# Prompt attention with two heads at a time on halves of TensorE, and probabilities kept twice

## What was changed

Heads go in pairs (c, with its two heads g2 = 0 and 1). The score products of the two heads alternate instruction by instruction on the two halves of TensorE's rows (contraction over partitions 0 to 63 and 64 to 127) and write different banks; one semaphore step stands for the pair. The value products load 64 columns each, head 0 to the left and head 1 to the right half of TensorE's columns, so that both write one bank, on partitions 0 to 63 and 64 to 127; VectorE gates and adds 128 partitions for a pair in four operations in place of five operations of 64 partitions for each head. Probabilities and statistics have four places (two pairs) in place of two; turned probabilities too, in memory of the query weights that are no longer used. TensorE's order becomes: scores of pair c+1, turn both heads of c, values of pair c-1. ScalarE's exponentials run two heads ahead of the copies, and VectorE divides head h before it masks head h+2.

```diff
@@ -2270,14 +2270,18 @@
 
     assert NP // HD <= TOP and NP <= 512
     with Scope(nc, "prm") as s:
-        A, B = s.sb("p_late", [P, 2, 512]), s.sb("p_early", [P, 2, 288])
-        st = s.sb("stats", [P, 2, 4, 6])
-        pt, ptc = s.sb("p_t", [P, 2, 6, P]), s.sb("p_cmp_t", [NSUB_P, 2, 2 * P])
+        A, B = s.sb("p_late", [P, 2, 2, 512]), s.sb("p_early", [P, 2, 2, 288])
+        st = s.sb("stats", [P, 2, 2, 4, 6])
+        free = K.wq[:, :, :, :].rearrange("p k j n -> p (k j n)")
+        pt = free[:, 0:24 * P].rearrange("p (x g k q) -> p x g k q", x=2, g=2, k=6)
+        ptc = free[0:NSUB_P, 24 * P:32 * P].rearrange("p (x g q) -> p x g q", x=2, g=2)
         tmp = s.sb("gated", [P, 3, NP])
-        bank = [s.bank(f"b{i}") for i in range(8)]
+        sa, sb, turn_bank = ([s.bank(f"{n}{i}") for i in range(2)] for n in ("late", "early", "turned"))
+        o, oc = s.bank("o"), s.bank("o_cmp")
         sc, nm, ex, pn, pmm, pev, pv, oev, dstep = (s.sem(n) for n in (
-            "scores", "max_ready", "exps", "p_normed", "p_turned", "p_copied", "pv", "o_done", "dve_step"))
+            "scores", "max_ready", "exps", "p_normed", "p_turned", "p_copied", "pv", "o_read", "dve_step"))
         cache = io["cache_slc_kv"].rearrange("n (q s) x g d -> (n q) (s x g d)", s=SUB)
+        half = lambda g2: slice(HD * g2, HD * g2 + HD)
         with nc.Block() as block:
             @block.gpsimd
             def _(pool):
@@ -2287,80 +2291,92 @@
 
             @block.tensor
             def _(pe):
-                def scores(h):
+                def scores(c):
+                    gp = c // 4
+                    if c:
+                        pe.wait_ge(nm, 2 * c)
+                    for br in range(2):
+                        for g2 in range(2):
+                            nc.tensor.matmul(sa[g2][:, 256 * br:256 * br + 256], Q.q[half(g2), c, P:NP],
+                                             K.kt[half(g2), 2 * br + gp, 0:NP], start=True, stop=True)
+                        for g2 in range(2):
+                            nc.tensor.matmul(sb[g2][:, P * br:P * br + P], Q.q[half(g2), c, 0:P],
+                                             K.kt[half(g2), 2 * br + gp, 0:P], start=True, stop=True)
+                    for x in range(2):
+                        for g2 in range(2):
+                            last = nc.tensor.matmul(sb[g2][:, 256 + 16 * x:272 + 16 * x], Q.q[half(g2), c, P * x:P * x + P],
+                                                    K.kc[half(g2), NB, gp, 0:NSUB_P], start=True, stop=True)
+                    last.then_inc(sc, 1)
+
+                def turn(h):
                     c, g2 = divmod(h, 2)
-                    gp, f = c // 4, slice(HD * g2, HD * g2 + HD)
-                    if h >= 2:
-                        pe.wait_ge(nm, h - 1)
-                    a, b = bank[2 * g2], bank[2 * g2 + 1]
-                    q0, q1 = Q.q[f, c, 0:P], Q.q[f, c, P:NP]
-                    for br in range(2):
-                        nc.tensor.matmul(a[:, 256 * br:256 * br + 256], q1, K.kt[f, 2 * br + gp, 0:NP], start=True, stop=True)
-                        nc.tensor.matmul(b[:, P * br:P * br + P], q0, K.kt[f, 2 * br + gp, 0:P], start=True, stop=True)
-                    for x, q in enumerate((q0, q1)):
-                        last = nc.tensor.matmul(b[:, 256 + 16 * x:272 + 16 * x], q, K.kc[f, NB, gp, 0:NSUB_P], start=True, stop=True)
-                    last.then_inc(sc, 1)
-
-                def turn(h):
-                    g2 = h % 2
+                    a, b = A[:, c % 2, g2], B[:, c % 2, g2]
                     pe.wait_ge(pn, h + 1)
                     if h:
                         pe.wait_ge(pev, h)
                     for k in range(4):
-                        nc.tensor.transpose(bank[4][:, P * k:P * k + P], A[:, g2, P * k:P * k + P], G.ident[:, :])
+                        nc.tensor.transpose(turn_bank[0][:, P * k:P * k + P], a[:, P * k:P * k + P], G.ident[:, :])
                     for k in range(2):
-                        nc.tensor.transpose(bank[5][:, P * k:P * k + P], B[:, g2, P * k:P * k + P], G.ident[:, :])
+                        nc.tensor.transpose(turn_bank[1][:, P * k:P * k + P], b[:, P * k:P * k + P], G.ident[:, :])
                     for x in range(2):
-                        last = nc.tensor.transpose(bank[5][0:NSUB_P, 256 + P * x:384 + P * x],
-                                                   B[:, g2, 256 + 16 * x:272 + 16 * x], G.ident[:, :])
+                        last = nc.tensor.transpose(turn_bank[1][0:NSUB_P, 256 + P * x:384 + P * x],
+                                                   b[:, 256 + 16 * x:272 + 16 * x], G.ident[:, :])
                     last.then_inc(pmm, 1)
 
-                def values(h):
-                    pe.wait_ge(pev, h + 1)
-                    if h:
-                        pe.wait_ge(oev, h)
-                    gp = h // 8
-                    col, o = slice(P * gp, P * gp + P), bank[6]
+                def values(c):
+                    gp, x = c // 4, c % 2
+                    pe.wait_ge(pev, 2 * c + 2)
+                    if c:
+                        pe.wait_ge(oev, c)
+                    col = lambda g2: slice(P * gp + HD * g2, P * gp + HD * g2 + HD)
                     for br in range(2):
-                        nc.tensor.matmul(o[:, 256 * br:256 * br + P], K.vn[:, 0, br, col], pt[:, h % 2, 4 + br, :], start=True, stop=True)
+                        for g2 in range(2):
+                            nc.tensor.matmul(o[half(g2), 256 * br:256 * br + P], K.vn[:, 0, br, col(g2)], pt[:, x, g2, 4 + br, :],
+                                             start=True, stop=True)
                         for k in range(2):
-                            nc.tensor.matmul(o[:, 256 * br + P:256 * br + 256], K.vn[:, k, br, col], pt[:, h % 2, 2 * br + k, :],
-                                             start=(k == 0), stop=(k == 1))
-                    nc.tensor.matmul(bank[7][:, 0:NP], K.vc[0:NCMP_P, NB, col], ptc[0:NCMP_P, h % 2, :], start=True, stop=True).then_inc(pv, 1)
-
+                            for g2 in range(2):
+                                nc.tensor.matmul(o[half(g2), 256 * br + P:256 * br + 256], K.vn[:, k, br, col(g2)],
+                                                 pt[:, x, g2, 2 * br + k, :], start=(k == 0), stop=(k == 1))
+                    for g2 in range(2):
+                        last = nc.tensor.matmul(oc[half(g2), 0:NP], K.vc[0:NCMP_P, NB, col(g2)], ptc[0:NCMP_P, x, g2, :],
+                                                start=True, stop=True)
+                    last.then_inc(pv, 1)
 
                 scores(0)
-                scores(1)
-                for h in range(NH):
-                    turn(h)
-                    if h + 2 < NH:
-                        scores(h + 2)
-                    values(h)
+                for c in range(DC):
+                    if c + 1 < DC:
+                        scores(c + 1)
+                    turn(2 * c)
+                    turn(2 * c + 1)
+                    if c:
+                        values(c - 1)
+                values(DC - 1)
 
             @block.scalar
             def _(act):
+                def exps(h):
+                    c, g2 = divmod(h, 2)
+                    a, b, t = A[:, c % 2, g2], B[:, c % 2, g2], st[:, c % 2, g2]
+                    act.wait_ge(nm, h + 1)
+                    parts = [(a[:, 0:256], 0), (a[:, 256:512], 1), (b[:, 0:P], 2), (b[:, P:256], 3), (b[:, 256:272], 4), (b[:, 272:288], 5)]
+                    for ap, k in parts:
+                        last = nc.scalar.activation(ap, ap, ACT.Exp, scale=SCALE, bias=t[:, 1, k:k + 1], accum_out=t[:, 2, k:k + 1])
+                    last.then_inc(ex, 1)
+
                 def copies(h):
+                    c, g2 = divmod(h, 2)
                     act.wait_ge(pmm, h + 1)
-                    if h >= 2:
-                        act.wait_ge(pv, h - 1)
-                    nc.scalar.copy(pt[:, h % 2, 0:4].rearrange("p k q -> p (k q)"), bank[4][:, :])
-                    nc.scalar.copy(pt[:, h % 2, 4:6].rearrange("p k q -> p (k q)"), bank[5][:, 0:256])
-                    nc.scalar.copy(ptc[:, h % 2, :], bank[5][0:NSUB_P, 256:512]).then_inc(pev, 1)
-
-                def exps(h):
-                    g2 = h % 2
-                    act.wait_ge(nm, h + 1)
-                    parts = [(A[:, g2, 0:256], 0), (A[:, g2, 256:512], 1), (B[:, g2, 0:P], 2), (B[:, g2, P:256], 3),
-                             (B[:, g2, 256:272], 4), (B[:, g2, 272:288], 5)]
-                    for ap, k in parts:
-                        last = nc.scalar.activation(ap, ap, ACT.Exp, scale=SCALE, bias=st[:, g2, 1, k:k + 1],
-                                                    accum_out=st[:, g2, 2, k:k + 1])
-                    last.then_inc(ex, 1)
+                    if c >= 2:
+                        act.wait_ge(pv, c - 1)
```

(104 more changed lines are left out.)

## What the kernel has to compute

```python
def masked_softmax(s, mask):
    s = jnp.where(mask, s.astype(jnp.float32), -jnp.inf)
    m = jnp.max(s, -1, keepdims=True)
    m = jnp.where(jnp.isfinite(m), m, 0.0)
    e = jnp.exp(s - m)
    return e / jnp.maximum(jnp.sum(e, -1, keepdims=True), 1e-30)
...
    s = jnp.einsum('qgid,ngd->qgin', qg, kc) * ATTN_SCALE
    c_end = jnp.arange(n_cmp) * CMP_STRIDE + CMP_BLOCK - 1
    p = masked_softmax(s, (c_end[None, :] <= q_pos[:, None])[:, None, None, :])
    o_cmp = jnp.einsum('qgin,ngd->qgid', p.astype(vc.dtype), vc)
...
    s2 = jnp.einsum('qgid,qgnkd->qgink', qg, kv[..., 0, :]) * ATTN_SCALE
    p2 = masked_softmax(s2.reshape(Q, N_KV_HEADS, HEADS_PER_KV, n_sel * SLC_BLOCK), mask)
...
    o_slc = jnp.einsum('qgim,qgmd->qgid', p2.astype(v_sel.dtype), v_sel)
...
    s = jnp.einsum('bqgid,bkgd->bqgik', qg, k) * ATTN_SCALE
    p = masked_softmax(s, mask[None, :, None, None, :])
    o = jnp.einsum('bqgik,bkgd->bqgid', p.astype(v.dtype), v)
...
    o = (gates[..., 0, :, None] * o_cmp.astype(f32) + gates[..., 1, :, None] * o_slc.astype(f32)
         + gates[..., 2, :, None] * o_win.astype(f32)).astype(w_o.dtype)
```

## The kernel as it stood

| what | us |
|---|---|
| median of three runs | 2467.23 |
| time of the profiled execution | 2467.69 |
| its span in the profile | 2465.9 |
| the prompt attention: first score product to last output | 1283.07 to 1414.23 |
| in its stretch of 60 us from 1290: PE, VectorE, ScalarE busy | 47.15, 42.44, 29.95 |
| in its stretch of 60 us from 1350: PE, VectorE, ScalarE busy | 49.86, 42.82, 25.92 |
| granted clock of TensorE, 1284 to 1308, in 8 us windows | 0.50 in each |
| the same, 1316 to 1356 | 1.00 in each |
| the same, 1356 to 1372 | 0.50 in each |
| the same, 1380 to 1396 | 1.00 in each |

### Its profile

One profiled execution on the slowest core, in us unless ns is written; L12 is line 12 of the kernel. 1 busy time (PEld: TensorE's weight loads), 2 busy tenths in 40 slices (PEclk: granted clock), 3 DMA queues, 4 the chain that ended last, 5 costly groups with the idle time before them and its releaser, 6 DMA issues. The chain is left out here.

```text
span 2465.9 us, 30100 instructions
## 1 busy us (share of the span) xinstructions
PE 2117.2 (86%) x11680; PEld 1718.7 (70%) x11681; DVE 1511.9 (61%) x2134; ACT 1101.7 (45%) x1672; POOL 74.7 (3%) x110
## 2 busy tenths in 40 slices
PE   6975788756999886998978888659999999999997
PEld 4753678754999764555766666547888888888886
DVE  4124799853444214775127655148888988888885
ACT  3113122211333114775134344036777767777773
POOL 4000000000000000000010000000000000000000
PEclk8986798858999997998858799869999999999999
DMA  5100100022543437431111085469999999999992
GB/s 196 69 0 9 39 1 1 1 109 69 171 167 142 138 148 255 178 163 18 29 58 80 9 325 214 89 216 337 357 355 364 360 355 367 355 358 366 354 357 87
DMA packets 291220, 448.00 MB, mean 182 GB/s; under 512 B 41880, under 2 KB 254088, under 8 KB 288626
## 3 DMA queue, kind: packets, MB, share of 16 engines
q1 hardware_dynamic: 287324, 374.61, 45.1%
q0 software_dynamic: 3456, 71.30, 7.0%
q10 hardware_dynamic: 294, 0.11, 0.0%
HBM read 438.53 MB, written 14.85 MB: 184 GB/s over the span
## 5 line engine op out<-in xcount | busy, mean ns | idle before, releaser
L2834 DVE TENSOR_TENSOR moe.w_gate_up_lo<-mw.raw,moe.w_gate_up_hi 128x2048 fp32r<-128x2048 f32 x176 | 402.8, 2289 | 87.5 <-ACT moe.w_gate_up_hi L2777 86.9
L2777 ACT CAST moe.w_gate_up_hi<-mw.raw 128x2048 fp32r<-128x2048 f32 x176 | 337.8, 1920 | 115.5 <-PE moe.b L1121 111.1
L1119 PE MATMUL moe.b<-moe.w_gate_up_hi,moe.x_block_hi 128*128 128x512 f32 x704 | 284.1, 404 | 1.4 <-DVE moe.x_block_lo L2834 1.4
L1121 PE MATMUL moe.b<-moe.w_gate_up_hi,moe.x_block_lo 128*128 128x512 f32 x704 | 276.3, 392 | 0.0
L1120 PE MATMUL moe.b<-moe.w_gate_up_lo,moe.x_block_hi 128*128 128x512 f32 x704 | 275.6, 391 | 0.0
L2834 DVE TENSOR_TENSOR moe.w_down_lo<-mw.raw,moe.w_down_hi 128x2048 fp32r<-128x2048 f32 x88 | 201.3, 2287 | 14.6 <-ACT moe.w_down_hi L2783 14.5
L2783 ACT CAST moe.w_down_hi<-mw.raw 128x2048 fp32r<-128x2048 f32 x88 | 168.3, 1913 | 47.5 <-PE moe.b L1121 46.1
L1534 DVE COPY cmp.rows_t<-cmp.b 64x256 f32<-64x256 f32 (+1 forms) x288 | 114.1, 396 | 72.7 <-PE cmp.b L1501 69.2
L1119 PEld LDWEIGHTS moe.b<-moe.w_gate_up_hi,moe.x_block_hi 128*128 128x128 f32 x704 | 133.1, 189 | 29.7 <-DVE moe.x_block_lo L2834 1.8
L1120 PEld LDWEIGHTS moe.b<-moe.w_gate_up_lo,moe.x_block_hi 128*128 128x128 f32 x704 | 133.2, 189 | 28.0
L1121 PEld LDWEIGHTS moe.b<-moe.w_gate_up_hi,moe.x_block_lo 128*128 128x128 f32 x704 | 132.9, 189 | 28.4
(11 more groups left out here) (579 smaller groups left out, 4049.5 us busy)
## 6 DMA issues: line engine op xcount, KB each, us to landing
mw.raw<-in_moe_w_gate SPq DMA_DIRECT2D x176, 512.0 KB, 6.0
mw.raw<-in_moe_w_up SPq DMA_DIRECT2D x176, 512.0 KB, 8.1
mw.raw<-in_moe_w_down SPq DMA_DIRECT2D x176, 512.0 KB, 6.8
rin.w_rkv<-in_rw_w_rkv SPq DMA_DIRECT2D x3, 4096.0 KB, 17.8
ffn.w<-in_ffn_w_gate SPq DMA_DIRECT2D x11, 1024.0 KB, 5.1
ffn.w<-in_ffn_w_up SPq DMA_DIRECT2D x11, 1024.0 KB, 7.4
ffn.w<-in_ffn_w_down SPq DMA_DIRECT2D x10, 1024.0 KB, 6.1
out_win_kv_sample<-in_state_win_kv SPq DMA_DIRECT2D x1, 8128.0 KB
```

Source lines behind the costliest of these rows:

```text
L1119: nc.tensor.matmul(out, w_hi, x_hi, start=start, stop=False)
L1121: return nc.tensor.matmul(out, w_lo, x_hi, start=False, stop=stop)
L2777: nc.scalar.copy(wgu_hi[:, h % 3], raw_gu(t, x)).then_inc(gu_high, 1)
L2834: return nc.vector.tensor_tensor(out, x, high, ALU.subtract)
```

## Forecast, written ahead of the run

The prediction took a ring of engines as the bound, closing over a pair at 13.1 us (15.8 at half clock). Stage about 119 us against 131, 12 less, one given back: 2456 us, range 2440 to 2471.

## Measured

The edit hardly moved the run time (-0.35%).

With the change the kernel takes 2461.19 us (median of 9 runs, 2456.1 to 2463.32) beside 2468.22 us before (median of 9 runs in the same comparison, 2463.2 to 2475.08): ratio 0.9965, 95% interval 0.9951 to 0.9978. It is 7 us, or 0.35%, faster.

What follows compares the result with a forecast made beforehand.

Steps and rivals of the forecast that it cites:

- the first two pairs and the end: Start and tail of the prompt attention: first two pairs cheaper, no separate size; included in 106 us full clock, 127 half.
- the ring: Prompt attention, per pair: mask, exponentials, copies, second head's turn, values, outputs and division; 13.1 us full clock, 15.8 half.
- Halves of TensorE overlap: Prompt attention's scores and values: two heads' products run together, halving TensorE's time; elsewhere 16 instructions of 512 columns took 1.92 us.
- bad case of 2487 us: Prompt attention: halves not overlapping add 2.2 us (4 at half clock) per ring; half clock throughout; chance of slower 0.17.
- Scores leave the ring: Prompt attention: TensorE's scores no longer sit in the old loop of engines, where VectorE idled 1.04 us for them.
- Mostly half clock: Prompt attention: TensorE about three quarters busy at half clock, where the stage begins; stage about 119 us, 12 less.
- half-clock pair, put at over 20 us: Old kernel's prompt attention, two heads at half clock: TensorE's 5.1 us of work a head, doubled, made over 20.
- The next stage gave back: Stage after the prompt attention: its colder start returns one of the 12 us gained.

## Review

### Why the prediction was right, and which of its terms was mis-sized

The prediction was 2456 us, 11 less than before, with 2440 to 2471 as its range; the kernel took 2461.19, 7 less.

**The main cause.** The change freed TensorE, but put each pair of heads into a new ring over all engines that takes 14.7 us, a little longer than the 13.9 that two heads took before where TensorE was not the limit. So the prompt attention became only 5.25 us shorter, 131.16 to 125.91. Cut at the first masks of the third and the eighth pair, before and after (the second list begins with the first mask of the second pair):

```profile
1315.33 0.69 DVE L2376 TENSOR_TENSOR prm.p_late<-prm.b,cp.mask_a 128x512 f32<-128x512 f32 x1 [1.04 <-PE prm.b L2301]
...
1390.75 0.69 DVE L2376 TENSOR_TENSOR prm.p_late<-prm.b,cp.mask_a 128x512 f32<-128x512 f32 x1 [1.04 <-PE prm.b L2301]
```

```profile
1292.85 0.69 DVE L2393 TENSOR_TENSOR prm.p_late<-prm.late,cp.mask_a 128x512 f32<-128x512 f32 x1 [1.93 <-PE prm.early L2307]
...
1304.38 0.69 DVE L2393 TENSOR_TENSOR prm.p_late<-prm.late,cp.mask_a 128x512 f32<-128x512 f32 x1 [3.90 <-PE prm.early L2307]
...
1377.77 0.68 DVE L2393 TENSOR_TENSOR prm.p_late<-prm.late,cp.mask_a 128x512 f32<-128x512 f32 x1
```

The five inner pairs took 75.4 us before and 73.4 after, 2.0 less. Before, two heads took 13.9 us where TensorE's granted clock was full (two rounds of 6.95) and 19.0 where it was half (two of 9.5), since there TensorE was busy without a gap. With the change an inner pair takes 14.2 to 15.3 us, at mean granted clocks from 0.76 down to 0.57. One of the five old pairs ran at half clock and was 4.3 us dearer than now; the other four took 14.1 us in the mean and were 0.6 cheaper than now. So in the inner pairs the change gained only where TensorE had been the limit, though it took 31.8 us of busy time from TensorE and 15.9 from VectorE over the stage. The other 3.2 us came from the first two pairs and the end together, 55.7 to 52.5; there two of the old rounds ran at half clock (9.44 and 9.50 us).

**What holds a pair at 14.7 us** is a ring: mask, exponentials, copies of the first head, turn of the second, values, outputs, division. The prediction forecast this ring at 13.1 us on full and 15.8 on half clock, and the measured pairs lie between. It was right, and a run shows the ring to be the cause: with the copies put ahead of the next exponentials on ScalarE, TensorE's wait for copies fell from 33.4 to 1.3 us, an inner pair from 14.7 to 12.8, the stage from 125.9 to 112.5, and the ratio to the kernel before from 0.9965 to 0.9914, with the same products at the same mean clock of 0.67. The order of one engine's stream held back more than the whole measured gain.

**Halves of TensorE overlap.** The prediction took this from another stage, where eight products on separate columns overlapped. It was right: the first score products of two heads now pass in 0.53 us, one head's before in 0.54. The Trainium skill, "TensorE: Matmul & The Clock Gate", Part 3 ("Packing small matmuls — row/col tiling"), says that products on separate tiles of the array run concurrently; the trace agrees with these two numbers. The overlap is needed: with the values issued head by head, so that the two halves did not work at the same time, the kernel was 0.19% slower than before the change (1.0019), with the scores issued so not measurably faster (0.9990, interval 0.9973 to 1.0006). For halves that do not overlap the prediction put 2.2 us more into each ring, and with values head by head an inner pair did take 2.2 us more. Its bad case of 2487 us does not follow from its sum, though: 4 us more in each of eight pairs at half clock gives about 2495, in the five inner pairs 2483.

**Scores leave the ring.** This held at the full clock only. With scores issued head by head, four inner pairs whose scores ran at full clock took 14.2 to 15.1 us, as with the change, but one whose scores ran at half clock took 18.0, and the first two pairs 31.7 us for 23.6.

**The second copy of the probabilities** had no term of its own in the prediction. With one copy in place of two the kernel is slower than before the change (1.0023): the second mask of a pair then waits 4.20 us for the second turn.

**Mostly half clock.** The forecast held: the granted clock had a mean of 0.67, which with two levels is half clock for two thirds of the stage (0.79 before). In one inner pair of the changed kernel the first turn ran at full clock (0.66 us for four instructions), TensorE idled 4.78 us, and the second turn ran at half (1.09).

**The term that was mis-sized** is the first two pairs and the end. The prediction put the stage at 119 us; with five inner pairs at the measured 14.7 (73.4 us), that leaves 45.6 for the rest, ten less than the 55.7 before. It measured 52.5: 23.6 to the third pair's first mask (32.3 before) and 29.0 from the eighth's (23.5 before). The lower clock alone doesn't make up for it: the prediction's own stage at half clock throughout, 127 us with pairs of 15.8, leaves 48. The two parts belong together, since masks now run further ahead of outputs: at the eighth pair's first mask the outputs of six heads are still to come, before those of four. At the start, at half clock, the masks of the second and third pair waited 1.93 and 3.90 us for scores. At the end VectorE waits for values 5.64 us, as in the inner pairs (4.6 to 5.6), and then, with no head left to mask, 6.83 and 1.46 us:

```profile
1389.57 0.42 DVE L2414 TENSOR_TENSOR prm.gated<-prm.o_cmp,cp.gate_prm 128x256 f32<-128x256 f32 x1 [5.64 <-PE prm.o_cmp L2341]
...
1401.40 0.42 DVE L2414 TENSOR_TENSOR prm.gated<-prm.o_cmp,cp.gate_prm 128x256 f32<-128x256 f32 x1 [6.83 <-PE prm.o_cmp L2341]
...
1404.80 0.42 DVE L2414 TENSOR_TENSOR prm.gated<-prm.o_cmp,cp.gate_prm 128x256 f32<-128x256 f32 x1 [1.46 <-PE prm.o_cmp L2341]
```

The granted clock of the end part also fell, from 0.92 to 0.65, and no run tells the waits and the clock apart there. These 7 us are more than the miss of 4; 2.2 us came back ahead of the stage, where nothing was changed. That part of the result is luck. The old kernel's half-clock pair, put at over 20 us by doubling TensorE's time, measured 19.0. The next stage gave back 1.6 us where one was forecast.

What stays open: how much the falling clock costs by itself, since no run held it up; why the stage begins 2.2 us earlier; and what the joint gating of two heads on VectorE is worth alone (its busy time fell by 15.9 us; it wasn't undone by itself).

### What to carry to other kernels

When work is taken from several engines of a pipelined loop, close the new ring before counting busy time: follow one item through all engines in their issue order, with each wait for a buffer, and price the loop by that sum; here 31.8 us less of TensorE gave 5.25 us. Look in the ring for an instruction that stands behind another item's work in its engine's stream only because of the order of two calls: here that order was worth 13.4 us of the stage, more than the change. Price the first rounds and the end by themselves, since with eight pairs they were 42% of the stage.

### What the runs showed of the hardware

fp32 products with 64 rows on the two halves of TensorE's rows, and with 64 columns on the two halves of its columns, overlapped almost fully. At the full clock a pair's values took 2.11 us in the end part (1402.57 to 1404.68), one head's 2.2 before:

```profile
1402.57 0.44 PE L2334 MATMUL prm.o<-cp.w_q,nsa.v_rows 128*64 128x128 f32 x4 [1.22 <-DVE prm.gated L2415]
...
1404.03 0.65 PE L2341 MATMUL prm.o_cmp<-cp.w_q,cp.v_cmp 15*64 15x256 f32 x4
```

Less work on TensorE went with a lower granted clock: 73.6 us busy of 125.9 at a mean of 0.67, where 105.4 of 131.2 had 0.79, so its shorter work ran at the slower level for more of the stage. The busy time alone does not tell the clock: with scores issued head by head TensorE was busy for 90.6 us of 136.7, at 0.63. The Trainium skill, "TensorE: Matmul & The Clock Gate", Part 1, says that the default state is the throttled one and that activity releases it; the means before and after the change agree.
